# The first microseconds of a decoder layer: order of the first transposes, transfers and splits, and twelve matmuls of ones

### Which function is being tuned?

```python
hn  = rmsnorm(x, norm_mix)                 # x: 256 tokens x 2048, float32
z   = gelu(hn @ w_in)                      # w_in: 2048 x 4096
u, v = split(z, 2)
v   = layernorm(v, ln_g, ln_b)             # then a causal 128 x 128 mix per group
y   = u * (einsum(w_s * causal, v) + b_s)
h   = x + y @ w_out                        # w_out: 2048 x 2048
h   = h + hier_moe(rmsnorm(h, norm_ffn))   # 32 experts of 2048 x 512, top 2
out = rmsnorm(h, norm_final)
```

### Which lines change?

The norm columns are transposed ahead of x. The first piece of x (512 columns) is loaded as 256 and 256 columns, and the transfers of w's first half chunks move ahead by half a piece of x. The first half chunk is cast and subtracted one k at a time, each after the x part of that k, and its twelve matmuls run k by k with the products of `w_lo` last. TensorE runs twelve matmuls of a 128 x 128 tile of ones into an unused bank before its first real work.

```diff
--- before.py
+++ after.py
@@ -43,6 +43,8 @@
 
     IN_ACC = 9
     NCHUNK = NCH * NEXP
+
+    WARM = 12
 
     MAXX = 16
     BREAK = NEXP // 2
@@ -164,6 +166,7 @@
         O_LAST = [XE, GU, TRX, Y]
 
         x_in = [sem(f"x_in{q}") for q in range(NB)]
+        x_first, hi_first, lo_first, ones_ready = sem("x_first"), sem("hi_first"), sem("lo_first"), sem("ones_ready")
         raw_in = [sem(f"raw_in{s}") for s in range(4)]
         chunk_in = [sem(f"chunk_in{s}") for s in range(NSLOT + 1)]
         last_in = sem("last_in")
@@ -276,10 +279,17 @@
             def load_chunk(i):
                 sp.dma_start(chunk_tile(i), expert_chunk(i)).then_inc(chunk_in[chunk_at(i)[0]], 16)
 
-            for q in range(NB):
-                cols = slice(q * NBLK, (q + 1) * NBLK)
-                sp.dma_start(h[:, :, cols], x[0, :, cols].rearrange("(t p) d -> p t d", p=P)).then_inc(x_in[q], 16)
-                load_half(w_in_half(D, q), 0, q, fresh=True)
+            def load_x(lo, hi, landed):
+                sp.dma_start(h[:, :, lo:hi], x[0, :, lo:hi].rearrange("(t p) d -> p t d", p=P)).then_inc(landed, 16)
+
+            load_x(0, 2 * P, x_first)
+            load_half(w_in_half(D, 0), 0, 0, fresh=True)
+            load_x(2 * P, NBLK, x_in[0])
+            load_half(w_in_half(D, 1), 0, 1, fresh=True)
+            for q in range(1, NB):
+                load_x(q * NBLK, (q + 1) * NBLK, x_in[q])
+                if q < NB - 1:
+                    load_half(w_in_half(D, q + 1), 0, q + 1, fresh=True)
 
             for n in range(2 * NB):
                 col = D + n * NBLK if n < NB else (n - NB) * NBLK
@@ -341,9 +351,9 @@
 
         @block.gpsimd
         def _(pool):
-            pool.memset(ones[:, :], 1.0).then_inc(p_step, 1)
+            pool.memset(ones[:, :], 1.0).then_inc(ones_ready, 1)
             pool.memset(eps_col[:, :], EPS).then_inc(consts, 1)
-            pool.wait_ge(p_step, 1)
+            pool.wait_ge(ones_ready, 1)
             pool.affine_select(out=ident[:, :], in_=ones[:, :], compare_op=ALU.is_equal, fill=0.0, base=0,
                                pattern=[[-1, P]], channel_multiplier=1).then_inc(consts, 1)
 
@@ -383,7 +393,7 @@
             pool.wait_ge(w2_done, 3)
             pool.tensor_tensor(weight_of[:, :, :], hot1, hot2, ALU.add).then_inc(weights_ready, 1)
 
-            steps = [1]
+            steps = [0]
 
             def then_step(ins):
 
@@ -439,18 +449,21 @@
             def square_x(t):
                 act.activation(v[:, t, :], h[:, t, :], ACT.Square, accum_out=ssq_x[:, t:t + 1]).then_inc(sumsq_x_done, 1)
 
-            hi_half(0, 0, fresh=True)
+            def x_hi(k):
+                act.wait_ge(xt_ps, k + 1)
+                act.activation(xhi(k), X[k % 4][:, 0:T], ACT.Copy, scale=g_mix[:, k:k + 1]).then_inc(xt_hi, 1)
+
             act.wait_ge(cols_ps, 1)
             act.copy(cols_T[:, :], Z[0][0][:, 0:2 * KD + GRP]).then_inc(cols_done, 1)
             act.wait_ge(cols_done, 1)
-            for hc in range(HC):
-                for k in (2 * hc, 2 * hc + 1):
-
-                    act.wait_ge(xt_ps, k + 1)
-                    act.activation(xhi(k), X[k % 4][:, 0:T], ACT.Copy, scale=g_mix[:, k:k + 1]
-                                   ).then_inc(xt_hi, 1)
-                if hc > 0:
-                    hi_half(0, hc, fresh=hc < 2)
+            for j in range(2):
+                x_hi(j)
+                act.wait_ge(raw_in[0], 16)
+                act.copy(w_hi[:, 0, j, :], w_raw[:, 0, j, :]).then_inc((hi_first, hi_done)[j], 1)
+            for hc in range(1, HC):
+                x_hi(2 * hc)
+                x_hi(2 * hc + 1)
+                hi_half(0, hc, fresh=hc < 2)
                 if hc == HC - 2:
                     for q in range(NB):
                         act.wait_ge(x_in[q], 16)
@@ -680,17 +693,21 @@
                 dve.tensor_tensor(w_lo[:, hc % 2, :, :], w_raw[:, hc % 4, :, :],
                                   w_hi[:, hc % 2, :, :].bitcast(F32), ALU.subtract).then_inc(lo_done, 1)
 
-            lo_half(0, 0)
+            def x_lo(k):
+                dve.wait_ge(xt_hi, k + 1)
+                dve.scalar_tensor_tensor(out=xlo(k), in0=X[k % 4][:, 0:T], scalar=g_mix[:, k:k + 1],
+                                         in1=xhi(k).bitcast(F32), op0=ALU.mult, op1=ALU.subtract).then_inc(xt_lo, 1)
+
             dve.wait_ge(cols_done, 1)
-            for hc in range(HC):
-                for k in (2 * hc, 2 * hc + 1):
-
-                    dve.wait_ge(xt_hi, k + 1)
-                    dve.scalar_tensor_tensor(out=xlo(k), in0=X[k % 4][:, 0:T], scalar=g_mix[:, k:k + 1],
-                                             in1=xhi(k).bitcast(F32), op0=ALU.mult, op1=ALU.subtract
-                                             ).then_inc(xt_lo, 1)
-                if hc > 0:
-                    lo_half(0, hc)
+            for j in range(2):
+                x_lo(j)
+                dve.wait_ge((hi_first, hi_done)[j], 1)
+                dve.tensor_tensor(w_lo[:, 0, j, :], w_raw[:, 0, j, :], w_hi[:, 0, j, :].bitcast(F32), ALU.subtract
+                                  ).then_inc((lo_first, lo_done)[j], 1)
+            for hc in range(1, HC):
+                x_lo(2 * hc)
+                x_lo(2 * hc + 1)
+                lo_half(0, hc)
 
             def v_block(n, x_scale=False):
 
@@ -1012,10 +1029,16 @@
 
         @block.tensor
         def _(pe):
+            pe.wait_ge(ones_ready, 1)
+            for _ in range(WARM):
+                pe.matmul(Z[1][0][:, 0:P], ones[:, :], ones[:, :], start=True, stop=True)
             pe.wait_ge(consts, IDENT_READY)
+            pe.wait_ge(cols_in, 16 * 3)
+            pe.transpose(Z[0][0][:, 0:2 * KD + GRP], col_rows[:, :], ident[0:2 * KD + GRP, 0:2 * KD + GRP]
+                         ).then_inc(cols_ps, 1)
 
             def transpose_x(k):
-                pe.wait_ge(x_in[k * P // NBLK], 16)
+                pe.wait_ge(x_first if k < 2 else x_in[k * P // NBLK], 16)
                 if k >= 4:
                     pe.wait_ge(xt_lo, k - 3)
                 for t in range(NT):
@@ -1035,9 +1058,9 @@
                                             start=False, stop=(k == KD - 1 and part == 2))
                     ins.then_inc((z_first, w_used)[t], 1)
 
-            def column_block(n, parity, ready=None, midway=None, last=False):
-
-                for hc in range(HC - 1 if last else HC):
+            def column_block(n, parity, ready=None, midway=None, last=False, first=False):
+
+                for hc in range(1 if first else 0, HC - 1 if last else HC):
                     pe.wait_ge(lo_done, HC * n + hc + 1)
                     for j in range(2):
                         k = 2 * hc + j
@@ -1057,17 +1080,28 @@
             for k in range(4):
                 transpose_x(k)
 
-            pe.wait_ge(cols_in, 16 * 3)
-            pe.transpose(Z[0][0][:, 0:2 * KD + GRP], col_rows[:, :], ident[0:2 * KD + GRP, 0:2 * KD + GRP]
-                         ).then_inc(cols_ps, 1)
             pe.wait_ge(cols_done, 1)
+
+            def first_matmuls():
+                for j in range(2):
+                    pe.wait_ge((hi_first, hi_done)[j], 1)
+                    pe.wait_ge(xt_lo, j + 1)
+                    for part, (a, b) in enumerate(((xhi, w_hi), (xlo, w_hi), (xhi, w_lo))):
+                        if part == 2:
+                            pe.wait_ge((lo_first, lo_done)[j], 1)
+                        for t in range(NT):
+                            ins = pe.matmul(Z[0][t][:, :], a(j)[:, t * P:(t + 1) * P], b[:, 0, j, :],
+                                            start=(j == 0 and part == 0), stop=False)
+                ins.then_inc(w_used, 1)
 
             def next_x(hc):
                 for k in (2 * hc + 4, 2 * hc + 5):
                     if k < KD:
                         transpose_x(k)
 
-            column_block(0, 0, lambda k: pe.wait_ge(xt_lo, k + 1), next_x)
+            first_matmuls()
+            next_x(0)
+            column_block(0, 0, lambda k: pe.wait_ge(xt_lo, k + 1), next_x, first=True)
             column_block(1, 1)
 
             pe.wait_ge(ws_masked, 1)
```

### What did one profiled run look like?

How to read it: one execution, slowest core, us unless ns; L and a number is a source line. 1 busy time by engine, 2 the same in 40 slices (tenths; PEclk the granted TensorE clock), 3 DMA queues, 4 the chain that set the end, 5 groups by cost and what they waited for, 6 DMA issues and landing times.

```text
span 1238.0 us, 17396 instructions
## 1 busy us (share of the span) xinstructions
PE 930.7 (75%) x7775; PEld 526.7 (43%) x7775; DVE 378.5 (31%) x479; ACT 223.3 (18%) x380; POOL 28.4 (2%) x60
## 2 busy tenths in 40 slices
PE   7999999999976767767777763866676667666674
PEld 6788788887433333333333321322233323322331
DVE  4554746445222222222222214222222222222214
ACT  5644555434100000000000000100000000000003
POOL 1100000000200000000000000000000000000003
PEclk9999999999997887887787886978878878888877
DMA  8877567857999999999999999999999999999993
GB/s 261 320 251 264 186 212 256 297 171 276 373 426 427 427 427 426 427 428 427 426 427 427 426 428 425 425 429 427 426 428 427 427 428 424 428 427 427 427 418 128
DMA packets 56811, 462.33 MB, mean 373 GB/s; under 512 B 4984, under 2 KB 5088, under 8 KB 31392
## 3 DMA queue, kind: packets, MB, share of 16 engines
q1 hardware_dynamic: 56000, 458.25, 90.6%
q0 software_dynamic: 656, 2.94, 0.7%
q10 hardware_dynamic: 80, 0.02, 0.0%
HBM read 459.09 MB, written 2.10 MB: 373 GB/s over the span
## 4 chain that ended last, share of the span: by engine, by line
DMA 55%; PE 39%; ACT 2%; DVE 2%; POOL 1%; issue 1%; POOLq 0%; SPq 0%; ACTq 0%; DVEq 0%
DMA slot<-in_e_w_up 54%; PE scattered_out L1049 19%; PE bank L1227 8%; PE bank L1252 5%; PE bank L1200 2%; PE scattered_out L1265 1%; PE bank L1209 1%; DMA w_raw<-in_a_w_out 1%; ACT arena L581 1%; POOL h L416 1%; DVE w_lo L680 1%; ACT w_hi L430 1%; PE bank L1093 1%; DMA w_raw<-in_a_w_in 0%; PE bank L1139 0%
## 5 line engine op out<-in xcount | busy, mean ns | idle before, releaser
L1227 PE MATMUL bank<-slot,arena 128*32 128x256 f32 x4064 | 343.8, 511 | 248.3 <-DMA slot<-in_e_w_up 247.1
L1227 PEld LDWEIGHTS bank<-slot,arena 128*32 128x32 f32 x4064 | 186.5, 145 | 415.0 <-issue 382.5
L922 DVE TENSOR_TENSOR acc<-scattered_out,acc 128x2048 f32<-128x2048 f32 x60 | 137.5, 2292 | 638.1 <-PE scattered_out L1265 638.1
L680 DVE TENSOR_TENSOR w_lo<-w_raw,w_hi 128x1024 fp32r<-128x1024 f32 x96 | 118.8, 1238 | 129.9 <-ACT w_hi L430 129.7
L1049 PE MATMUL scattered_out<-w_hi,xT_first 128*128 128x512 f32 x384 | 126.7, 400 | 3.4 <-DVE xT_first L689 1.9
L430 ACT CAST w_hi<-w_raw 128x1024 fp32r<-128x1024 f32 x96 | 100.9, 1051 | 138.0 <-PE scattered_out L1049 130.6
L1049 PE MATMUL scattered_out<-w_hi,xT_second 128*128 128x512 f32 x376 | 122.0, 396 | 0.5 <-DVE w_lo L680 0.5
L1252 PE MATMUL bank<-slot,arena 128*32 128x512 f32 x1024 | 116.5, 595 | 2.2 <-DVE arena L916 2.2
L591 ACT COPY arena<-bank 128x256 f32<-128x256 f32 x32 | 11.9, 372 | 563.5 <-PE bank L1227 563.5
L1049 PEld LDWEIGHTS scattered_out<-w_hi,xT_first 128*128 128x128 f32 x384 | 72.8, 190 | 22.1 <-issue 2.8
L1049 PEld LDWEIGHTS scattered_out<-w_hi,xT_second 128*128 128x128 f32 x376 | 70.6, 188 | 17.1 <-DVE w_lo L680 0.9
(11 more groups left out here) (176 smaller groups left out, 416.6 us busy)
## 6 DMA issues: line engine op xcount, KB each, us to landing
slot<-in_e_w_gate SPq DMA_DIRECT2D x63, 2048.0 KB, 39.9
slot<-in_e_w_up SPq DMA_DIRECT2D x63, 2048.0 KB, 44.3
slot<-in_e_w_down SPq DMA_DIRECT2D x62, 2048.0 KB, 39.1
w_raw<-in_a_w_in SPq DMA_DIRECT2D x64, 512.0 KB, 4.0
w_raw<-in_a_w_out SPq DMA_DIRECT2D x32, 512.0 KB, 4.2
slot<-in_e_w_down SPq DMA_DIRECT2D x4, 1024.0 KB, 25.0
h<-in_x SPq DMA_DIRECT2D x4, 512.0 KB, 7.2
acc<-in_e_w_up SPq DMA_DIRECT2D x1, 2048.0 KB, 10.3
```

The costliest lines, as they stand in the source:

```text
L680: dve.tensor_tensor(w_lo[:, hc % 2, :, :], w_raw[:, hc % 4, :, :], w_hi[:, hc % 2, :, :].bitcast(F32), ALU.subtract).then_inc(lo_done, 1)
L922: dve.tensor_tensor(acc[:, t, :], OUT[:, :], (acc if e else h)[:, t, :], ALU.add).then_inc(acc_done, 1)
L1227: ins = pe.matmul(GU[c * CAP:(c + 1) * CAP, 0:256], xeT[:, k % KC, 2 * a + k // KC, :], tiles[c // 2][:, k, (c % 2) * 256:(c % 2 + 1) * 25 ...
```

### How fast was the old version?

| what | value |
|---|---|
| time, median of 3 runs | 1239.74 us (1239.44 to 1240.37) |
| profiled execution, its own time | 1239.77 us |
| its span | 1238.0 us |
| PE busy | 930.7 us (75%) |
| DVE busy | 378.5 us (31%) |
| ACT busy | 223.3 us (18%) |
| transferred | 462.33 MB, mean 373 GB/s |

### Did it help?

The edit hardly moved the run time (-0.31%).

The kernel after takes 1236.26 us (median of 6 runs, 1235.59 to 1237.68) against 1240.05 us of the kernel before (median of 6, 1239.29 to 1241.25). The ratio is 0.9969 with a 95% interval of 0.9958 to 0.9979, that is 2.6 to 5.2 us less. The profiled executions had spans of 1238.0 us before and 1235.5 us after.

What follows compares the result with a forecast made beforehand. TensorE was taken to bind up to about 315 us, the experts' weight transfers after that. An earlier start, 2.6 us with partial and 3.2 us with full warming, summed to 2.5 to 3.2 us off: 1236.8 us, range 1235.7 to 1238.1.

Steps and rivals of the forecast that it cites:

- A saving in the first microseconds reaches the end: Whole kernel: expert transfers start when TensorE's progress frees their slots, so time saved at the start should reach the end.
- undiminished: From start to end of the kernel: the early saving, 2.5 to 3.2 us, should arrive in full.
- the first wait for weights: Experts' stage of the kernel before: first wait on a weight transfer, read as beginning at 342.26 us.
- w lands near 6.1 us and sets the start: Start: w's earlier landing, with columns ready, puts the first real matmul near 7.0 us, 2.6 us earlier.
- the way to the slow side: Start: columns or ones hold TensorE, x's 1 KB pieces travel slower, extra instructions add 0.5 us: 1240.2 us; chance slower 0.03.
- What splitting x is worth: Start: halving the bytes ahead of w lands w near 6.1 us, earlier by half of 1.26 us.
- The second half chunk is set by ScalarE and VectorE, so the ones bring little: Second half chunk: waits for ScalarE until about 9.85 us, VectorE adds 1.22 us; TensorE goes on near 11.1 us, 3.2 us earlier.
- Slow first matmuls: First twelve matmuls before the change: 4.49 us against 2.77 us later, beginning at about 0.43 us each despite full granted clock.
- partly warmed: First twelve matmuls: if the ones warm TensorE only partly, the gain is the earlier first matmul, 2.6 us.
- fully warmed: First twelve matmuls: take 2.8 us, end near 9.8 us; TensorE goes on near 11.1 us, 3.2 us earlier.

### Why was the prediction right, and where a step failed?

The forecast was 2.5 to 3.2 us off, most likely 1236.8 us; measured were 1236.26 us, and 3.24 us less at the issue of the first weight transfer on the chain that ended last (339.02 against 342.26 us). The main cause: TensorE's second half chunk of matmuls starts at 11.39 us instead of 14.33 us, 2.94 us earlier, and what follows keeps that lead to within 0.3 us (2.68 to 3.24 us). No single part of the change makes it. Undoing one part at a time moves that start later by 1.03 us (x's first piece in one transfer), 0.84 us (no ones), 0.83 us (first half chunk of w cast whole) and 0.79 us (norm columns transposed after x). That adds up to 3.49 us, 0.55 us more than the whole, so the parts share some of the gain. (The first two undone together cost 1.77 us, not 1.87 us.) Each of these is read from one trace, and landings differ between kernels that load the same way, by 0.3 us for the columns (5.41 to 5.70 us) and by 0.9 us for x's next 256 columns (6.17 us with the columns transposed last, 7.03 us in the kernel after), so the split among the parts is no sharper than that.

**A saving in the first microseconds reaches the end: right, as far as the runs can tell.** TensorE is the limit up to about 315 us and the experts' transfers hang on its progress. The lead was 2.95 us at 37.57 us, 2.68 us at 150.51 us and 3.24 us at 339.02 us. The 0.6 us won back is no work saved: the kernel before was held briefly near 220 us behind a half chunk of w_out that took 9.67 us to land beside an expert's transfer, and the new timing escaped it. What took the 0.3 us ahead of that stays open. With x's first piece whole a pause of 1.1 us near 80 us cut the lead from 1.91 us, and 1.38 us were left at the third expert's matmuls, near 337 us. So "undiminished" holds to some tenths of a microsecond and not exactly. What the prediction read as the first wait for weights, at 342.26 us, is the issue of a transfer; TensorE's own first long pause for weights ends at 363.32 us, and at 360.20 us in the kernel after.

**w lands near 6.1 us and sets the start: half right, and this is the step that failed.** It did land at 6.15 us, measured in the kernel whose cast waits for w alone, against 6.75 us in the kernel before with only the ones added; in the kernel after itself it landed at 5.97 us. But w set nothing. The prediction took the norm columns as ready by then. The chain went through them: their third transfer, 4 KB issued at 1.78 us, ended at 5.70 us, 2 us after x's first 256 columns (3.73 us); their transpose started at 5.83 us ahead of x's, x's high part at 6.53 us, the cast of w at 6.90 us with no wait for w. The first real matmul came at 7.76 us, not at 7.0 us. Of these 0.8 us, 0.4 us are the later start of x's high part. The rest lies in the steps after it, 1.23 us instead of 0.9 us: the cast ended at 7.51 us, the matmul also waits for x's low part, which the prediction left out and which VectorE ended at 7.61 us, and it started 0.15 us behind that. What was named as the way to the slow side, columns holding the in-order TensorE, did happen, and cost part of the gain instead of all.

**What splitting x is worth was named for the wrong reason.** With x's first piece whole again the second half chunk started 1.03 us later, because the small transfers of the columns ended later: at 5.41, 5.57, 5.68 and 5.70 us in four traced kernels with x split, at 6.53, 6.53, 6.56 and 6.73 us in four with x whole. The page "DMA: Bandwidth & Descriptors" of the Trainium skill, section "Queues, rings and completion order", says that the queues of two issuing engines have rings on the same 16 transfer engines, which take turns packet by packet. The eight landings agree with columns that take turns with x's and w's rows. Whether the 1 KB rows (2 KB before) or the 256 KB less ahead of w bring the columns in sooner was not tried.

**The second half chunk is set by ScalarE and VectorE, so the ones bring little: right, the size somewhat low.** Forecast were 11.1 us with full speed and about 0.6 us later without (3.2 against 2.6 us off); measured 11.39 us and, without the ones, 12.23 us, 0.84 us later. (The prediction's own terms put ScalarE's end at 9.75 us, where it says 9.85 us; measured 10.08 us.) Counted from the first real matmul to the transposes behind the twelve, the ones shorten TensorE's work from 4.09 us (7.79 to 11.88 us) to 2.85 us (7.76 to 10.61 us), by 1.24 us; 0.4 us of that it gives back waiting for the second low part of w. In the kernel before, where that part was ready first, the ones alone moved the second start by 1.51 us, from 14.33 to 12.82 us.

**Slow first matmuls: right.** Without the ones, matmuls of 512 columns start 0.43 to 0.46 us apart, later 0.23 us, which is the spacing of the 1.2 GHz level and then about that of the 2.4 GHz level. The row of that stretch, 4 to 12 us, of the kernel without the ones says:

```profile
4.00:12.00 8.00, 6.40 (x23) 5.09 (x24) 4.11 (x7) 3.74 (x8) 0.00 (x0) 1.00 1.03 378
```

Its columns are the stretch, its length, the busy time and count of PE, PEld, DVE, ACT and POOL, the granted clock (1.00), the transfer share and GB/s. The granted clock is full all along, so the slow start has to be read from the spacing. The page "TensorE: Matmul & The Clock Gate" of the Trainium skill, section "Wait — 56ns, not 53.3ns?", gives 426.7 ns and 215.7 ns from start to start for 512 columns when cold and warm; the trace agrees with the first, at 0.43 us, and is a little longer in the second, at 0.23 us.

**The time itself.** 1236.26 us lies 0.5 us under the forecast, and the 2.94 us at the second half chunk lie beside the 2.9 us that the forecast settled on. That closeness is in part luck. The 2.9 us were chosen between partly warmed and fully warmed; the ones warmed fully (2.85 us from the first matmul to the next transposes, forecast 2.8 us), for which the forecast was 3.2 us, and the late columns took 0.3 us back. And the medians differ by 3.8 us where the trace has 3.24 us. The last 896 us, bound by transfers, vary by about a microsecond: in the kernel after and the six variants, what the profiled execution's span saved was from 0.7 us less to 1.3 us more than the lead at the third expert's matmuls. The same shows in the times: with the ones alone TensorE was 1.45 us ahead at the third expert, but the time only 0.1 us below that of before (1239.78 against 1239.91 us, interval of the ratio 0.9985 to 1.0004).

### What carries over to other kernels?

At the start of a kernel, follow the wait that ends last and not the largest transfer: here a transfer of 4 KB for constants, issued beside the bulk loads, landed at 5.4 to 6.7 us and, once its transpose stood first, held the first work. Before giving a speed-up of the first matmuls its full price, look whether the next operands are ready: the same twelve ones were worth 1.51 us in one order of the start and 0.84 us in the other. Shifts of one or two microseconds in a kernel of 1240 us are better read at fixed places of the trace than in the total, and the place has to lie ahead of any stretch where transfers of different sizes collide.

### What was not expected of the hardware?

- Splitting x's first piece on one queue (256 and 256 columns, rows of 1 KB, instead of 512, rows of 2 KB) moved another queue's small transfer by 0.8 to 1.3 us: the columns landed at 6.53 to 6.73 us in four kernels and at 5.41 to 5.70 us in four.
- TensorE kept its full speed over a pause of 2.47 us: the twelve matmuls behind it took 3.01 us, against 4.49 us without the ones.
- The same twelve matmuls of ones took between 4.34 and 5.37 us (24 instructions each time, all from 1.05 us). With 5.37 us they held the columns' transpose until 6.35 us:

```profile
1.05 5.37 PE L1031 MATMUL scattered_out<-arena 128*128 128x128 f32 x24 [1.05 <-POOL arena L354]
...
6.35 0.25 PE L1034 MATMUL scattered_out<-ident,arena 40*128 40x40 f32 x1
```

That kernel is the one with the first half chunk cast whole, where ScalarE was busy with w until 7.2 us, so it cost nothing there.

- A half chunk of 512 KB that landed in 4.0 us in the median took 9 to 10 us beside a 2 MB expert transfer, and whether TensorE had to wait for it differed between kernels whose second twelve matmuls started at 12.22 and 12.23 us.
